# Weight ring of 18 chunks and three buffers for high halves, in a decoder layer on eight cores

### What is the reference?

```python
mod = (silu(c) @ w_ada + b_ada)                      # 2048 -> 6 x 2048
h   = rms_norm(x, g0) * (1 + mod[1]) + mod[0]
q, k, v, p, gb, gc, hc, gl = split(h @ w_in)         # 2048 -> 2304 + 512 + 3*512 + 6144
br_c = combine(dilated attention, 3 head groups) @ w_attn_br
br_a = (pooled means - p, per group) * pool_scale @ w_pool_br
br_b = (gb * causal_dwconv(gc * hc)) @ w_conv_br
merged = sum_i sigmoid(gl[i]) * br_i
x   = x + mod[2] * rms_norm(merged @ w_o, g1)
h2  = rms_norm(x, g2) * (1 + mod[4]) + mod[3]
up  = causal_dwconv(h2 @ w_up)                       # 2048 -> 2 x 5632
x   = x + mod[5] * rms_norm((gelu(up_gate) * up_val) @ w_down, g3)
```

### What does the change do?

Two of the five buffers for high halves are taken away, and the ring of raw chunks gets their room: 18 chunks, in nine transfers' worth of places. Nothing else is edited; all waits follow the two numbers.

```diff
-RAW = 16
-HI = 5
+RAW = 18
+HI = 3
```

### What did one profiled run look like?

How to read it: one execution, slowest core, us unless ns; L and a number is a source line. 1 busy time by engine, 2 the same in 40 slices (tenths; PEclk the granted TensorE clock), 3 DMA queues, 4 the chain that set the end, 5 groups by cost and what they waited for, 6 DMA issues and landing times.

```text
span 1086.6 us, 12656 instructions; the slowest of 8 cores (1083.5 to 1086.6 us)
## 1 busy us (share of the span) xinstructions
PE 963.2 (89%) x4664; PEld 611.4 (56%) x4664; DVE 745.8 (69%) x956; ACT 615.3 (57%) x828; POOL 101.2 (9%) x117
## 2 busy tenths in 40 slices
PE   4667879998899887989998896999999999999997
PEld 1135555564476554656664563666666666666664
DVE  1334454332468475748778877999999999997875
ACT  1312222113467464646663766888878888866763
POOL 3000001000200270030003200000001000000000
PEclk9968889999999998989999998999999999999999
DMA  9999999999999999999999999999999999999997
GB/s 280 325 345 338 334 341 336 335 343 340 322 341 344 302 328 340 343 327 332 345 339 332 340 341 337 336 338 343 328 336 346 333 339 341 330 344 334 338 343 242
DMA packets 51776, 361.33 MB, mean 333 GB/s; under 512 B 7033, under 2 KB 7299, under 8 KB 8111
## 3 DMA queue, kind: packets, MB, share of 16 engines
q1 hardware_dynamic: 48928, 352.88, 95.9%
q0 software_dynamic: 2784, 7.62, 2.2%
q10 hardware_dynamic: 2, 0.01, 0.0%
HBM read 359.29 MB, written 1.20 MB: 332 GB/s over the span
## 4 chain that ended last, share of the span: by engine, by line
DMA 38%; PE 36%; DVE 17%; ACT 4%; issue 2%; POOL 1%; DVEq 0%; ACTq 0%; POOLq 0%
DMA raw<-in_weights 35%; DVE wlo L1687 12%; PE Y L456 8%; PE Y L458 7%; PE Y L457 7%; DMA bias_cols<-in_b_cols 3%; ACT whi L1285 3%; DVE t L1570 2%; PE M L694 2%; PE S L694 2%; PE S L456 1%; PE S L457 1%; PE S L458 1%; PE Y L710 1%; PE Y L712 1%
## 5 line engine op out<-in xcount | busy, mean ns | idle before, releaser
L1687 DVE TENSOR_TENSOR wlo<-raw,whi 128x1024 fp32r<-128x1024 f32 x480 | 583.6, 1258 | 167.2 <-ACT whi L1285 157.9
L1285 ACT CAST whi<-raw 128x1024 fp32r<-128x1024 f32 x480 | 488.7, 1050 | 284.9 <-DMA raw<-in_weights 259.1
L456 PE MATMUL Y<-whi,hMh 128*97 128x512 f32 x672 | 275.7, 410 | 31.7 <-DVE wlo L1687 31.2
L458 PE MATMUL Y<-wlo,hMh 128*97 128x512 f32 x672 | 268.0, 399 | 0.0
L457 PE MATMUL Y<-whi,hMl 128*97 128x512 f32 x672 | 267.3, 398 | 0.0
L456 PEld LDWEIGHTS Y<-whi,hMh 128*97 128x97 f32 x672 | 110.8, 165 | 101.1 <-DVE wlo L1687 58.5
L458 PEld LDWEIGHTS Y<-wlo,hMh 128*97 128x97 f32 x672 | 110.8, 165 | 47.6
L457 PEld LDWEIGHTS Y<-whi,hMl 128*97 128x97 f32 x672 | 111.1, 165 | 41.7 <-issue 0.8
L694 PE MATMUL M<-raw,cZ 128*32 128x512 f32 (+1 forms) x480 | 67.7, 592 | 19.3 <-DMA raw<-in_weights 19.3
L694 PE MATMUL S<-raw,cZ 128*32 128x512 f32 (+1 forms) x352 | 47.8, 592 | 13.2 <-DMA raw<-in_weights 13.2
L949 POOL TENSOR_TENSOR f_sb<-t,t 128x388 f32<-128x388 f32 x11 | 22.7, 2062 | 322.1 <-DVEq L1574 322.1
(11 more groups left out here) (369 smaller groups left out, 998.7 us busy)
## 6 DMA issues: line engine op xcount, KB each, us to landing
raw<-in_weights SPq DMA_DIRECT2D x336, 1024.0 KB, 17.6
xW<-in_xW POOLq DMA_DIRECT2D x4, 1024.0 KB, 24.0
x<-in_xN POOLq DMA_DIRECT2D x1, 512.0 KB, 9.6
k_s<-in_k_cache POOLq DMA_DIRECT2D x1, 390.0 KB, 12.1
v_s<-in_v_cache POOLq DMA_DIRECT2D x1, 384.0 KB, 14.3
out_y<-mg SPq DMA_DIRECT2D x3, 128.0 KB, 2.3
vn<-in_w_pool_grp POOLq DMA_DIRECT2D x2, 128.0 KB, 8.6
counts<-in_counts POOLq DMA_DIRECT2D x1, 194.0 KB, 16.2
```

The lines of the kernel that those rows point to most:

```text
L456: pe.matmul(dst, xh, hi, start=first, stop=False, skip_group_check=True)
L458: return pe.matmul(dst, xh, lo, start=False, stop=last, skip_group_check=True)
L1285: act.copy(whi[m % HI], raw[n % RAW]).then_inc(w_hi, 1)
L1687: dve.tensor_tensor(wlo[n % RAW], raw[n % RAW], whi[m % HI], ALU.subtract).then_inc(w_lo, 1)
```

### How long did it take before?

| | before |
|---|---|
| time, median of 3 runs | 1095.62 us (1088.83 to 1096.91) |
| profiled execution, own time | 1088.38 us |
| its span, slowest core | 1086.6 us (cores: 1083.5 to 1086.6) |
| mean granted TensorE clock, core shown | 0.964 |
| PE / DVE / ACT / POOL busy | 963.2 / 745.8 / 615.3 / 101.2 us |
| DMA | 361.33 MB, mean 333 GB/s |

### What did the forecast say?

The prediction took the kernel to be bound by its weight stream: 1095.6 us plus 12 for VectorE's stands in the up projection, less 3 for the deeper ring, gave 1105 us, range 1089 to 1142 us.

### Did it help?

The edit cost 3.6% of the run time.

| | before | after |
|---|---|---|
| time, median | 1094.87 us (1088.83 to 1096.91, 4 runs) | 1131.24 us (1127.48 to 1133.61, 4 runs) |
| ratio | | 1.0356, 95% interval 1.0317 to 1.0395 |
| span of the core shown | 1086.6 us | 1125.6 us |
| DMA, mean | 333 GB/s | 321 GB/s |
| first / last PSUM evacuation of the up projection starts | 682.9 / 942.8 us | 692.4 / 988.3 us |

The last row is the distance of the last evacuation from the first, over 21 units. The kernel became 3.6% slower. The span grew by 39.0 us, in three parts: the first unit of the up projection ends 9.5 us later, the 21 units after it take 295.9 us instead of 259.9 (+36.0), and what follows takes 137.3 us instead of 143.8 (-6.5). The other cores agree: compared core by core the 21 units grow by 36.3 to 39.3 us.

The account below looks back on a forecast made before the run.

Parts of the forecast that it names:

- The stream of weights binds, at 338 GB/s: From 50 us on, DMA engines 96 to 100% busy at about 338 GB/s; a 0.524 MB chunk arrives every 1.55 us.
- A chunk needs 3.9 us through its buffer: Between cast and matmuls: 1.05 us cast, 1.26 subtraction, about 1.6 matmuls; three buffers allow a chunk every 1.3 us.
- two stands of VectorE: Up projection: casts waiting for a buffer idle VectorE about 0.65 us, twice per unit; 22 x (1.3 - 0.75) = 12 us.
- The deeper ring gives 3 us: Weight stream: one more transfer ahead fills places where the DMA queue ran dry, without raising its rate; 3 us in all.
- The dip that it was to fill: Stretch 350 to 380 us: 306 GB/s instead of 338, 2.8 us lost, some of which the ring should win back.
- The other stretches keep up: Early and last stretches: engines are less loaded and should keep up with three buffers; no loss counted.

### Why was the prediction wrong in size and right in direction?

The prediction was slower, 1105 us, range 1089 to 1142 us; measured were 1131.24 us, a ratio of 1.0356 (1.0317 to 1.0395). The forecast loss of about 10 us was 36 us.

- **Main cause: two high buffers less.** With three of them and the old ring of 16 chunks the kernel took 1128.09 us, ratio 1.0347 (1.0325 to 1.0369), the whole loss. The prediction named this place, the up projection, and VectorE's and ScalarE's other work between the casts as the reason. Both held: the up projection, counted over the 21 of its 22 units behind the first, grew by 36.0 us of the 39.0 us of span, and with VectorE's eight tap operations of each unit left out (two of the three taps of the FFN's convolution), three buffers and the ring of 18 took 1091.61 us, a ratio of 1.0004 (0.9993 to 1.0014). The same left out with five buffers changed nothing (1.0008). ScalarE's other work was never taken out; it shows as 1.15 us on the round below.
- **The stream of weights binds, at 338 GB/s.** True before and no longer true in the up projection after, which ran at 302 GB/s with no cast waiting for the DMA.
- **A chunk needs 3.9 us through its buffer, so three buffers allow one every 1.3 us, faster than the 1.55 us of the stream.** Right as a bare number: in the down projection three buffers moved 344 GB/s. But the up projection had less room than that: even without the taps its round through three buffers took 12.41 us for eight chunks, 1.55 us a chunk.
- **The step that failed: two stands of VectorE, 0.65 us each, in each of the 22 units of eight chunks, less the 0.75 us that it has to spare, in all 12 us.** A unit grew from 12.38 to 14.09 us, by 1.71 us and not by 0.55, so the term was 36 us. It was counted as an idle account of one engine, from one place in a trace where hardly anything waited for a buffer (6 times and 1.4 us in all between 700 and 900 us), and VectorE's free time was subtracted. After the change VectorE was 85% busy instead of 94%: its free time grew and gave nothing back. What counts is the closed round, the chain of work from one release of a buffer to the same release eight chunks later: cast 0.92, ScalarE's other work 1.15, cast 0.97, subtraction 1.22, taps 2.11, two subtractions 3.24, matmuls and transposes of three chunks 4.87, together 14.48 us for eight chunks, and 13.91 in every second unit. None of these pieces of work is new; with five buffers the wait for a buffer hardly ever bound, and with three it closes them into a round. Two runs changed the round with the same work and three buffers: the high buffer released two matmuls (0.46 us) earlier cut the rounds to 14.02 and 13.47 us and the kernel to 1120.76 us (1.0239); VectorE's taps in two bursts, with one subtraction between them, cut the rounds to 13.89 and 13.67 us and the kernel to 1120.47 us (1.0253). The first was forecast by the round; the second was not, as the round had been expected to stay as it was.
- **The deeper ring gives 3 us.** It gave nothing that can be measured (1.0356 with it, 1.0347 without, intervals of 0.2 to 0.4% on either side). The dip that it was to fill only moved: from 350 to 380 us the stream carried 306 GB/s before and 332 after, but the slice behind, from 366 to 394 us, shows 307. Over 340 to 400 us it was 319 GB/s before, 322 after, and 319 with three buffers and the old ring. Why it dips was not tested.
- **The other stretches keep up.** By the stream they did, nearly: 333 GB/s up to 350 us before and after, and 336 and 333 from 380 to 690 us. The 9.5 us by which the first unit ended later and the 6.5 us less behind the up projection are not explained one by one. But TensorE being late on the ring is not the stream being late: with three buffers and no taps the up projection's last evacuation came 8 us later than before (951.0 against 942.8 us) and the time was unchanged. Four buffers with the old ring behaved alike: 0.37 us more per unit, 8 us over the up projection, and only 0.25% in the kernel.

The Trainium skill, page "Perfetto Trace Analysis", section "Identifying Performance Opportunities", says that bubbles which repeat through a stretch on the engine that should be saturated can mean too few buffers. The trace after agrees as to the buffers, although no engine was saturated there: between 700 and 900 us ScalarE waited 85 times for a high buffer, 53.0 us in all, against 6 times and 1.4 us before. One of VectorE's subtractions on the round takes 2.04 us instead of 1.22, once in two units, while GpSimd forms a product. Of this the table in "Specifications" of the Trainium skill's "GPSIMD Engine Reference" says that GpSimd shares its SBUF interfaces with VectorE and contends with VectorE instructions that have two SBUF inputs. This case's numbers fit that for one of the two subtractions that overlap the product, while the other, begun 0.04 us before it, took its usual 1.23 us. The slow one came with each of the ten products seen and not in the units between, but no run took GpSimd's product away, so the cause is not shown.

### What carries over to other kernels?

The number of staging buffers between several engines is judged by the round they close: follow one buffer from its fill through everything that each engine does, in its program order, until it comes free, its other work included, and compare this time with what the input delivers for as many chunks; a buffer more or less moves the round by the one stage that frees it, here 1.38 us in a unit. As long as the round is shorter than the delivery, a buffer is worth nothing (with the taps left out three and five buffers took the same time), and beyond that point it costs what it adds to the round: from five buffers to four a unit grew by 0.37 us, from four to three by 1.34. So a spare buffer of a late stage can be worth much more than two places of an input ring, which gave nothing here. A round is also the longest of several paths: shortening a piece of one helps only down to the next longest, as here, where a subtraction longer by 0.82 us made the round longer by 0.57. When a change leaves every engine less busy and the DMA slower, look in the chain of waits for the place where it returns to itself.

### What did the runs show of the hardware that was not expected?

A 128x1024 float32 subtraction on VectorE, 1.22 us otherwise, took 2.04 us as the second of two that overlapped a product of two 128x388 tensors on GpSimd (2.06 us). Over a kernel this is small, but on a closed round it comes back each time: the round with the product was 0.57 us longer than the other, in every second unit, and only 0.22 us longer once VectorE's taps were done in two bursts. That the product is the cause is not shown.

The busy share of the DMA engines hardly shows a starved stream: at 302 GB/s instead of 338, 11% less, it read 0.94 instead of 1.00 and all its digits of that stage stayed 9. The GB/s are the row to read.
